# A stick-breaking attention whose causal mask moves from VectorE into the logits

## The chip, the cores and the metric

The kernel runs on one core of a Trainium2 chip. The metric is the device time of one execution in microseconds, as the median of several runs. The core has a matrix engine (TensorE, in the profile PE for matmuls and PEld for the loading of their stationary operand), VectorE (DVE), ScalarE (ACT), GpSimd (POOL), SyncE (SP) and 16 DMA engines. The engines run their own instruction streams in order and meet at semaphores.

## The reference

One residual block over 16 meta tokens and 512 tokens of width 1024, in float32. A normalised input is projected; a gated convolution and an attention of 8 heads of 64 are mixed by two gates and projected back; then a retrieval layer (PEER) picks 128 of 16384 single-neuron experts for each token, and a last norm follows. What matters here is the attention:

```python
z = jnp.einsum('bhqd,bhkd->bhqk', qb, kb) * scale
past = s_pos < t_pos
log_one_minus = jnp.where(past, jax.nn.log_sigmoid(-z), 0.0)
suffix = lax.cumsum(log_one_minus, axis=3, reverse=True) - log_one_minus
a = jnp.where(past, jnp.exp(jax.nn.log_sigmoid(z) + suffix), 0.0)
out = jnp.einsum('bhqk,bhkd->bhqd', a, vb)
```

A key that is not strictly in the past of its query has the weight zero, and adds nothing to the sum over the keys behind it.

## The kernel before, in words

Tokens stand in tiles of 128. A query tile f (0 to 3) sees f + 2 blocks of 128 keys (the first block holds the meta tokens, with zeros ahead of them). The logits are kept transposed, keys on partitions and queries along the row, one block of 128 x 128 for each key block; only the last block, the diagonal one, holds keys that are not past.

For each head, five steps follow one another:

- TensorE, `logits`: f + 2 matmuls of 64 rows (L1089), into PSUM.
- ScalarE, `attn`: Abs, Exp and Ln in a row over all blocks, the softplus without its linear part. VectorE, `attn`: one operation adds the maximum of logit and zero (L838), a second multiplies the diagonal block by the 0/1 mask `past` (L840), so that a key that is not past has softplus zero.
- TensorE, `attn`: a triangle of minus ones times each block (L1101), and minus ones for the blocks behind (L1106), both added into the same PSUM as the logits. After that PSUM holds the logarithm of the weights.
- VectorE, `sums`: the minimum of the diagonal block and zero (L849), since an entry that is not past could be large; ScalarE, `weights_of`: one exponential over the other blocks, a second over the diagonal one; VectorE, `weights_of`: the diagonal block times `past` again (L856).
- TensorE, `values`: f + 2 matmuls with the values (L1120); ScalarE, `attended`, copies the result out.

The steps of three heads are laid into one another: in the step n of `attention`, head n is at its logits and softplus, head n-1 at its weights, head n-2 at its values. Query tile 0 runs alone, in `first_front`, with the projections of the block between the heads (`proj`, L1075), as long as there are any: heads 6 and 7 have none. After it come the gates (`gate_units`, L1144). From then on an expert batch runs in each step: four rows of 128 tokens are gathered by GpSimd from the table (L550), VectorE takes their dot products (L971) and makes coefficients, ScalarE writes them on diagonals, and TensorE adds the value halves by matmuls with these diagonals (L1289); a few rows a batch are added by VectorE instead (L995). Query tile 1 runs in the batches 6 to 15 of the first token tile; tiles 2 and 3 in the last seven batches of the first and the first eleven of the second. The search for the next token tile's experts (`topk`) goes on VectorE in quarters, one in each batch.

The order on each engine is the order in which `step`, `attention` and `first_front` call the phases of that engine, and nothing overtakes. A gather waits until its slot, one of ten (fourteen later), was freed by TensorE's or VectorE's use of the row in it.

Of the kernel before, what the change touches and what calls it, by code (L numbers as in the profile page):

```python
# [22 lines left out]
ALU = mybir.AluOpType  # L23
ACT = mybir.ActivationFunctionType
AX_X = mybir.AxisListType.X

P = 128
# [11 lines left out]
SEL = HEADS * TOPK  # L39
EPS = 1e-6  # L40
NEG = -3.0e38
GELU_A = 0.044715
GELU_B = 1.5957691216057308

# [50 lines left out]
def hybrid_block(nc, xT, x, g1, cw, g2, gf, sk, weights, table, out):  # L95
    with ExitStack() as ctx:
        def sb(name, shape, dt=F32):
            return ctx.enter_context(nc.sbuf_tensor(name, shape, dt))
# [5 lines left out]
        ident = sb("ident", [P, P])  # L104
        neg_ones = sb("neg_ones", [P, P])
        neg_tri = sb("neg_tri", [P, P])
        past = sb("past", [P, P])
        iota16 = sb("iota16", [P, TOPK])
        eps = sb("eps", [P, 1])
        g1_sb = sb("g1_sb", [P, DC])  # L110
# [55 lines left out]
        coef = sb("coef", [P, 2, BATCH])  # L166
        diag = sb("diag", [P, 2 * BATCH, P])
        ones = diag[:, 0, :]

        pf = ctx.enter_context(nc.psum_tensor("pf", [P, 4, 512], F32))  # L170
        px = ctx.enter_context(nc.psum_tensor("px", [P, D], F32))
# [18 lines left out]
        ln_ready = sem("ln_ready")  # L190
        sp_ready = sem("sp_ready")
        tri_mm = sem("tri_mm")
        mn_ready = sem("mn_ready")
        ex_ready = sem("ex_ready")
        at_ready = sem("at_ready")
        o_mm = sem("o_mm")
        o_ev = sem("o_ev")
        gate_mm = sem("gate_mm")
# [112 lines left out]
        def attention(n, units, f, before, after, batch):  # L311

            stages = [(h,) if 0 <= h < SB_HEADS else () for h in (n, n - 1, n - 2)]
            for phase, part in (("values", stages[2]), ("logits", stages[0]), ("proj", units)):
                before.get(phase, nothing)(f, part)
            batch()
            for phase, part in (("values", stages[2]), ("sums", stages[1]), ("logits", stages[0]),
                                ("weights", stages[1]), ("proj", units)):
                after.get(phase, nothing)(f, part)

        def first_front(before, after):
# [43 lines left out]
        def step(j, b, batch, before, after):  # L365
# [23 lines left out]
            if j == 0 and b < PAIR_AT:  # L389
                halves = HALVES.get(b, ())  # L390
                if b == PRIME_AT:
                    before.get("prime", nothing)(1)
                if b == NORM_AT:
                    before.get("norm", nothing)(1)
                if b == FOLD_AT:
                    before.get("fold", nothing)(j)
                if b in GATES:
                    before.get("gate units", nothing)(1, GATES[b])
                    before.get("gates", nothing)(1, GATES[b])
                if b in OUTS:  # L400
                    before.get("out", nothing)(1, OUTS[b])
                if 6 <= b < PRIME_AT:
                    attention(b - 6, halves, 1, before, after, one_batch)
                else:
                    before.get("proj", nothing)(1, halves)
                    one_batch()
                    after.get("proj", nothing)(1, halves)
                if b in GATES:
                    after.get("gate units", nothing)(1, GATES[b])
                    after.get("gates", nothing)(1, GATES[b])  # L410
                if b == FOLD_AT:
                    after.get("root", nothing)(1)
                if b == NORM_AT:
                    after.get("norm", nothing)(1)
            elif j < 2:

                n = NBATCH * j + b - PAIR_AT
                stages = [((2 + m // SB_HEADS, (m % SB_HEADS,)) if 0 <= m < 2 * SB_HEADS else (2, ()))
                          for m in (n, n - 1, n - 2)]
                before.get("values", nothing)(*stages[2])  # L420
                before.get("logits", nothing)(*stages[0])
                if j == 1:
                    if b == NORM_AT:
                        before.get("pair norm", nothing)()
                    if b == FOLD_AT:
                        before.get("fold", nothing)(j)
                    for d in PAIR_GATES.get(b, ()):
                        before.get("pair gates", nothing)(d)
                    if b in PAIR_BRANCHES:
                        before.get("pair branches", nothing)(PAIR_BRANCHES[b])  # L430
                    if b in PAIR_OUTS:
                        before.get("pair out", nothing)(PAIR_OUTS[b])
                one_batch()
                after.get("values", nothing)(*stages[2])
                after.get("sums", nothing)(*stages[1])
                after.get("logits", nothing)(*stages[0])
                after.get("weights", nothing)(*stages[1])
                if j == 1:
                    if b == 3:
                        after.get("residual", nothing)()  # L440
                    for d in PAIR_GATES.get(b, ()):
                        after.get("pair gates", nothing)(d)
                    if b in PAIR_BRANCHES:
                        after.get("pair branches", nothing)(PAIR_BRANCHES[b])
                    if b in PAIR_OUTS:
                        after.get("pair out", nothing)(PAIR_OUTS[b])
                    if b == FOLD_AT:
                        after.get("pair root", nothing)()
                    if b == NORM_AT:
                        after.get("pair norm", nothing)()  # L450
            else:
                one_batch()
# [74 lines left out]
        def _(pool):  # L527
# [2 lines left out]
                                    pattern=[[-1, P]], channel_multiplier=1)  # L530
            nc.gpsimd.affine_select(out=neg_tri[:], in_=neg_ones[:], compare_op=ALU.is_ge, fill=0.0, base=0,
                                    pattern=[[-1, P]], channel_multiplier=1)
            nc.gpsimd.affine_select(out=past[:], in_=ones, compare_op=ALU.is_gt, fill=0.0, base=0,
                                    pattern=[[1, P]], channel_multiplier=-1)
            nc.gpsimd.iota(iota16[:], pattern=[[1, TOPK]], base=0, channel_multiplier=0,
                           allow_small_or_imprecise_dtypes=True).then_inc(s_masks, 1)
# [26 lines left out]
        def _(eng):  # L563
# [87 lines left out]
            def weights_of(f, heads):  # L651

                nk = f + 2
                for h in heads:
                    e = h % 2
                    last = sp[:, e, (nk - 1) * P:nk * P]

                    eng.wait_ge(mn_ready, SB_HEADS * f + h + 1)
                    activation(sp[:, e, 0:(nk - 1) * P], logit_banks(f, h)[:, 0:(nk - 1) * P], ACT.Exp)
                    activation(last, last, ACT.Exp).then_inc(ex_ready, 1)  # L660

            def attended(f, heads):

# [125 lines left out]
        def _(eng):  # L789
# [42 lines left out]
            def attn(f, heads):  # L832

                nk = f + 2
                for h in heads:
                    s = sp[:, h % 2, 0:nk * P]
                    eng.wait_ge(ln_ready, SB_HEADS * f + h + 1)
                    link(dve.scalar_tensor_tensor(out=s, in0=logit_banks(f, h)[:, 0:nk * P], scalar=0.0, in1=s,  # L838
                                                  op0=ALU.max, op1=ALU.add))
                    dve.tensor_tensor(diagonal(f, h), diagonal(f, h), past[:], ALU.mult).then_inc(sp_ready, 1)  # L840

            def diagonal(f, h):
                return sp[:, h % 2, (f + 1) * P:(f + 2) * P]

            def sums(f, heads):
                for h in heads:
                    eng.wait_ge(tri_mm, SB_HEADS * f + h + 1)

                    dve.tensor_scalar(diagonal(f, h), logit_banks(f, h)[:, (f + 1) * P:(f + 2) * P], 0.0, None,  # L849
                                      ALU.min).then_inc(mn_ready, 1)  # L850

            def weights_of(f, heads):

                for h in heads:
                    eng.wait_ge(ex_ready, SB_HEADS * f + h + 1)
                    dve.tensor_tensor(diagonal(f, h), diagonal(f, h), past[:], ALU.mult).then_inc(at_ready, 1)  # L856

            def gates(f, d):

# [144 lines left out]
            def last(j):  # L1004
# [3 lines left out]
                                         op0=ALU.mult, op1=ALU.mult).then_inc(out_ready, 1)  # L1008

            dve.memset(neg_ones[:], -1.0)  # L1010
            dve.memset(ones, 1.0).then_inc(s_fill, 1)
            dve.memset(eps[:], EPS)
            dve.memset(hT[:, :, 0:PAD], 0.0)
# [4 lines left out]
            eng.wait_ge(taps_in, 16 * 2)  # L1018
            program(batch,
                    before={"norm": norm, "pair norm": pair_norm},  # L1020
                    after={"head": head, "proj": proj, "logits": attn, "sums": sums, "weights": weights_of,
                           "gates": gates, "topk": topk, "tile": scale_out, "end": last,
                           "pair branches": pair_branches})

# [2 lines left out]
        def _(eng):  # L1027
# [52 lines left out]
            def logits(f, heads):  # L1080

                nk = f + 2
                for h in heads:
# [4 lines left out]
                    for m in range(nk):  # L1088
                        ins = mm(logit_banks(f, h)[:, m * P:(m + 1) * P], kT[r, h // 2, m * P:(m + 1) * P],  # L1089
                                 qT[r, h // 2, col(f):col(f) + P],  # L1090
                                 start=(m % 4 == 0), stop=False, skip_group_check=True)
                    ins.then_inc(z_mm, 1)

            def attn(f, heads):
# [15 lines left out]
            def values(f, heads):  # L1110

                nk = f + 2
                for h in heads:
                    e = h % 2
                    r = slice(64 * e, 64 * e + 64)
                    if h >= 2 or f > 2:
                        eng.wait_ge(o_ev, SB_HEADS * f + h - 1)
                    eng.wait_ge(at_ready, SB_HEADS * f + h + 1)
                    for m in range(nk):
                        ins = mm(px[r, 0:P], v[:, m, 64 * h:64 * h + 64], sp[:, e, m * P:(m + 1) * P],  # L1120
                                 start=(m == 0), stop=(m == nk - 1))
# [231 lines left out]
```

## Time and profile before

| | |
|---|---|
| median of 3 runs | 1692.52 us (1690.72 to 1696.7) |
| the profiled execution | 1694.93 us, its span 1693.2 us |
| TensorE busy (matmul) | 1516.3 us, 90% |
| VectorE busy | 1199.0 us, 71% |
| ScalarE busy | 343.7 us, 20% |
| GpSimd busy | 636.8 us, 38% |
| bytes moved | 647.16 MB, 382 GB/s in the mean |
| mean granted TensorE clock | 0.959 of full speed |

The span is the time from the first to the last instruction on the chip; the execution's time holds a little more. The busy share of an engine is a mean over stages with different limits, so it doesn't tell what a change in one stage is worth. [...] A float32 matmul is recorded as two matmuls with a load each, so "x4" on TensorE means two. [...]

### The profile page before, as it was taken

The page shows a single profiled execution, that of the slowest core. Times are in us where ns is not written, and L with a number is a line of the kernel's source. Part 1 is how long each engine was busy: PE and PEld are TensorE (multiplying, and loading weights), DVE is VectorE, ACT ScalarE, POOL GpSimd, SP SyncE. Part 2 cuts the span into 40 slices and gives each one's busy share as a digit, 9 for nine tenths or more (in the row PEclk, how much of TensorE's full clock was granted, in tenths as well). Part 3 has the DMA queues.
Part 4 walks back from the last instruction along what each step waited for, and adds up shares of the span by engine and source line. Part 5 has one row for each costly group of instructions (what it writes and reads, how often), then busy time and mean ns, then how long its engine had stood idle before and what let it go on. Part 6 is the DMA issues. An engine that isn't in the chain of part 4 may idle for free.

```text
span 1693.2 us, 17676 instructions
## 1 busy us (share of the span) xinstructions
PE 1516.3 (90%) x5988; PEld 928.8 (55%) x5988; DVE 1199.0 (71%) x3408; ACT 343.7 (20%) x988; POOL 636.8 (38%) x520
## 2 busy tenths in 40 slices
PE   8998899999998999999989998889987787878786
PEld 7887566656664666677767554445542333333332
DVE  0302877987756778888788677777777777777774
ACT  1312112221112333332111212111111111111111
POOL 0000333333422343433434345545555545444440
PEclk9999999999998999999999999999999899899989
DMA  8457999989999999999999999999999999999994
GB/s 301 173 197 263 376 405 384 388 336 367 422 420 421 417 366 356 390 346 408 421 421 421 408 417 421 421 421 421 420 422 422 421 420 420 421 419 415 414 414 176
DMA packets 91594, 647.16 MB, mean 382 GB/s; under 512 B 10224, under 2 KB 12272, under 8 KB 13552
## 3 DMA queue, kind: packets, MB, share of 16 engines
q0 software_dynamic: 73728, 536.90, 77.4%
q1 hardware_dynamic: 15584, 103.37, 15.6%
q10 hardware_dynamic: 2192, 5.77, 0.9%
q8 instruction: 47, 0.77, 0.2%
q14 instruction: 43, 0.35, 0.1%
HBM read 643.90 MB, written 2.10 MB: 382 GB/s over the span
## 4 chain that ended last, share of the span: by engine, by line
PE 54%; DMA 29%; DVE 11%; ACT 2%; issue 2%; POOL 2%; DVEq 0%; POOLq 0%; ACTq 0%
PE py L1289 23%; DMA rows<-table,idx 22%; DMA front<-table,idx 6%; PE pf L1075 6%; DVE rows L971 4%; PE px L1253 3%; PE pf L1144 3%; PE pf L1194 2%; PE pf L1067 2%; PE pf L1106 2%; PE pf L1208 2%; PE pf L1089 2%; PE px L1120 2%; PE pf L1155 1%; PE pf L1101 1%
## 5 line engine op out<-in xcount | busy, mean ns | idle before, releaser
L550 POOL DMA_INDIRECT rows<-table,idx x440 | 545.0, 1239 | 927.5 <-PE py L1289 621.7
L1289 PE MATMUL py<-rows,diag 128*128 128x512 f32 x1460 | 698.7, 631 | 116.2 <-ACT diag L568 116.2
L1289 PEld LDWEIGHTS py<-rows,diag 128*128 128x128 f32 x1460 | 287.6, 202 | 486.8 <-issue 325.7
L971 DVE CUSTOM_DVE_ANT_0 rows<-rows,h 128x1024 f32<-128x1024 f32 x348 | 411.3, 1222 | 95.9 <-DMA rows<-table,idx 94.9
L568 ACT ACTIVATE g_exp<-g_arg 128x4 f32<-128x4 f32 x128 | 26.2, 205 | 898.7 <-DVE g_arg L980 898.7
L1289 PE MATMUL py<-front,diag 128*128 128x512 f32 x288 | 135.4, 621 | 26.7 <-ACT diag L568 26.7
L568 ACT ACTIVATE diag<-ident,coef 128x128 f32<-128x128 f32 x437 | 141.7, 391 | 83.0 <-DVE coef L984 81.7
L1075 PE MATMUL pf<-front,wring 128*128 128x144 f32 (+1 forms) x640 | 148.0, 389 | 2.5 <-DVE front L800 2.5
L971 DVE CUSTOM_DVE_ANT_0 rows<-rows,front 128x1024 f32<-128x1024 f32 x92 | 110.2, 1223 | 40.5 <-DMA rows<-table,idx 40.2
L550 POOL DMA_INDIRECT front<-table,idx x72 | 90.8, 1260 | 89.7 <-PE py L1289 55.3
L1075 PEld LDWEIGHTS pf<-front,wring 128*128 128x128 f32 x640 | 99.6, 190 | 44.1 <-issue 3.7
L1289 PEld LDWEIGHTS py<-front,diag 128*128 128x128 f32 x288 | 55.7, 199 | 102.2 <-issue 64.1
L995 DVE SCALAR_TENSOR_TENSOR h<-rows,coef,h 128x1024 f32<-128x1024 f32 x73 | 93.8, 1285 | 2.6
L1253 PEld LDWEIGHTS px<-h2T,wring 128*128 128x128 f32 x640 | 75.1, 194 | 4.6 <-issue 3.8
L1253 PE MATMUL px<-h2T,wring 128*128 128x128 f32 x640 | 75.7, 277 | 0.0
L838 DVE SCALAR_TENSOR_TENSOR sp<-pf,sp 128x256 f32<-128x256 f32 (+3 forms) x32 | 19.9, 622 | 64.6 <-ACT sp L568 64.6
L568 ACT ACTIVATE front<-pf 128x256 f32<-128x256 f32 (+4 forms) x51 | 27.0, 533 | 176.4 <-PE pf L1075 73.1
L1144 PEld LDWEIGHTS pf<-front,wring 128*128 128x128 f32 x512 | 60.1, 197 | 2.7 <-issue 2.7
L1144 PE MATMUL pf<-front,wring 128*128 128x128 f32 x512 | 60.5, 280 | 0.0
L568 ACT ACTIVATE sp<-sp 128x128 f32<-128x128 f32 (+5 forms) x114 | 57.4, 504 | 2.6
L1194 PE MATMUL pf<-front,wring 128*128 128x256 f32 x256 | 56.6, 380 | 0.0
L568 ACT ACTIVATE sp<-pf 128x512 f32<-128x512 f32 (+3 forms) x72 | 35.7, 496 | 101.6 <-PE pf L1144 58.0
(162 smaller groups left out, 1498.2 us busy)
## 6 DMA issues: line engine op xcount, KB each, us to landing
wring<-weights SPq DMA_DIRECT2D x96, 1024.0 KB, 8.7
rows<-table,idx POOLq DMA_INDIRECT x440, 16.4
x<-x ACTq DMA_DIRECT2D x4, 512.0 KB, 7.3
front<-xT ACTq DMA_DIRECT2D x1, 1536.0 KB, 8.0
front<-table,idx POOLq DMA_INDIRECT x72, 21.0
sk_sb<-sk SPq DMA_DIRECT2D x1, 1024.0 KB, 18.9
out<-x ACTq DMA_DIRECT2D x2, 512.0 KB, 5.9
out<-h ACTq DMA_DIRECT2D x2, 512.0 KB, 7.7
```

Source lines behind the costliest of these rows:

```text
L550: nc.gpsimd.indirect_dma_start(out=row_of(SEL * j + at), out_offset=None, in_=table, in_offset=bass.IndirectOffsetOnAxis(ap=idx[:, j % 2, ...
L568: return nc.scalar.activation(*a, **k)
L971: ins = dve.tensor_tensor_reduce(out=row[:, 0:D], in0=row[:, 0:D], in1=h2_of(j), scale=1.0, scalar=0.0, op0=ALU.mult, op1=ALU.add, accum_o ...
L995: dve.scalar_tensor_tensor(out=acc, in0=row, scalar=coef[:, u, s:s + 1], in1=acc, op0=ALU.mult, op1=ALU.add).then_inc(acc_done, 1)
L1067: ins = mm(two_banks(u)[:, t // 2, 256 * (t % 2):256 * (t % 2) + 256], hT[:, c, P * t:P * t + P], w[:, c, :], start=(c == 0), stop=(c == D ...
L1075: ins = mm(two_banks(u)[:, half, 0:n], w[:, c, half * P:(half + 1) * P], hT[:, c, lo(g):lo(g) + n], start=(c == 0), stop=(c == DC - 1))
L1089: ins = mm(logit_banks(f, h)[:, m * P:(m + 1) * P], kT[r, h // 2, m * P:(m + 1) * P], qT[r, h // 2, col(f):col(f) + P], start=(m % 4 == 0) ...
L1106: ins = mm(logit_banks(f, h)[:, 0:m * P].rearrange("p (m n) -> p m n", n=P), neg_ones[:], src, start=False, stop=True, skip_group_check=True)
L1144: ins = mm(pf[:, 0, (2 * k + half) * P:(2 * k + half + 1) * P], w[:, c, half * P:(half + 1) * P], h_tile(f)[:, c, :], start=(c == 0), stop ...
L1194: ins = mm(pf[:, d % 2, 256 * half:256 * half + 256], w[:, c, half * P:(half + 1) * P], hT[:, c, P:3 * P], start=(c == 0), stop=(c == DC - 1))
L1253: ins = mm(query_bank(f, h)[:, t * P:(t + 1) * P], w[:, c, t * P:(t + 1) * P], h2T[:, c, :], start=(c == 0), stop=(c == DC - 1))
L1289: ins = mm(py[:, 512 * half:512 * half + 512], diag[:, BATCH * u + s, :], row[:, D + 512 * half:D + 512 * half + 512], start=False, stop=F ...
```

## The change

The mask becomes part of the logits. A constant `hide` of 128 x 128 holds zero where a key is past and -1e30 elsewhere; TensorE adds it to the diagonal block by one more matmul with the identity, as the last of `logits`. Softplus of such an entry is zero, and so is the exponential of its sum. So the two products with `past` and the minimum are dropped, with their semaphores, and one exponential takes all blocks straight from PSUM. The phase `sums` is gone; `weights` now stands ahead of `logits`, so ScalarE makes the weights of head n-1 before the softplus of head n. At the start VectorE fills one more tile with zeros, from which `hide` is made.

```diff
-            for phase, part in (("values", stages[2]), ("sums", stages[1]), ("logits", stages[0]),
-                                ("weights", stages[1]), ("proj", units)):
+            for phase, part in (("values", stages[2]), ("weights", stages[1]), ("logits", stages[0]),
+                                ("proj", units)):
...
-                after.get("sums", nothing)(*stages[1])
+                after.get("weights", nothing)(*stages[1])
                 after.get("logits", nothing)(*stages[0])
-                after.get("weights", nothing)(*stages[1])
...
-            nc.gpsimd.affine_select(out=past[:], in_=ones, compare_op=ALU.is_gt, fill=0.0, base=0,
+            nc.gpsimd.affine_select(out=hide[:], in_=zeros, compare_op=ALU.is_gt, fill=HIDE, base=0,
...
-                    eng.wait_ge(mn_ready, SB_HEADS * f + h + 1)
-                    activation(sp[:, e, 0:(nk - 1) * P], logit_banks(f, h)[:, 0:(nk - 1) * P], ACT.Exp)
-                    activation(last, last, ACT.Exp).then_inc(ex_ready, 1)
+                    eng.wait_ge(tri_mm, SB_HEADS * f + h + 1)
+                    activation(sp[:, h % 2, 0:nk * P], logit_banks(f, h)[:, 0:nk * P], ACT.Exp).then_inc(ex_ready, 1)
...
-                    link(dve.scalar_tensor_tensor(out=s, in0=logit_banks(f, h)[:, 0:nk * P], scalar=0.0, in1=s,
-                                                  op0=ALU.max, op1=ALU.add))
-                    dve.tensor_tensor(diagonal(f, h), diagonal(f, h), past[:], ALU.mult).then_inc(sp_ready, 1)
...
-                    dve.tensor_scalar(diagonal(f, h), logit_banks(f, h)[:, (f + 1) * P:(f + 2) * P], 0.0, None,
-                                      ALU.min).then_inc(mn_ready, 1)
...
-                    dve.tensor_tensor(diagonal(f, h), diagonal(f, h), past[:], ALU.mult).then_inc(at_ready, 1)
+                    dve.scalar_tensor_tensor(out=s, in0=logit_banks(f, h)[:, 0:nk * P], scalar=0.0, in1=s,
+                                             op0=ALU.max, op1=ALU.add).then_inc(sp_ready, 1)
...
+            dve.memset(zeros, 0.0)
             dve.memset(ones, 1.0).then_inc(s_fill, 1)
...
+                    ins = mm(logit_banks(f, h)[:, (nk - 1) * P:nk * P], ident[:], hide[:],
+                             start=False, stop=False, skip_group_check=True)
                     ins.then_inc(z_mm, 1)
...
-                    eng.wait_ge(at_ready, SB_HEADS * f + h + 1)
+                    eng.wait_ge(ex_ready, SB_HEADS * f + h + 1)
```

On TensorE, at the last head of query tile 0, where no projection is left, this stood in a row before (`front` holds queries, keys and values, `px` and `pf` are PSUM):

```order
L1120 MATMUL px<-sp,front 64x128 x2
L1089 MATMUL pf<-front 128x128 x2
L1101 MATMUL pf<-sp,neg_tri 128x128 x2
L1106 MATMUL pf<-sp,neg_ones 128x128
L1120 MATMUL px<-sp,front 64x128 x2
L1144 MATMUL pf<-front,wring 128x128 x32
```

And this stands there now:

```order
L1101 MATMUL px<-sp,front 64x128 x2
L1068 MATMUL pf<-front 128x128 x2
L1071 MATMUL pf<-hide,ident 128x128
L1082 MATMUL pf<-sp,neg_tri 128x128 x2
L1087 MATMUL pf<-sp,neg_ones 128x128
L1101 MATMUL px<-sp,front 64x128 x2
L1125 MATMUL pf<-front,wring 128x128 x32
```

One matmul has come between the logits and the triangle, ahead of the signal that ScalarE waits for.

On VectorE, in a step of query tile 1 between a quarter of the search and the convolution, before (`sp` is the softplus, later the weights; L815 to L822 are the convolution, which waits for a copy by ScalarE):

```order
L924 CAST topf<-topi 128x32
L849 TENSOR_SCALAR sp<-pf 128x128
L838 SCALAR_TENSOR_TENSOR sp<-pf,sp 128x384
L840 TENSOR_TENSOR sp<-sp,past 128x128
L856 TENSOR_TENSOR sp<-sp,past 128x128
L815 COPY cu<-carry 128x2
```

And now:

```order
L902 CAST topf<-topi 128x32
L833 SCALAR_TENSOR_TENSOR sp<-pf,sp 128x384
L810 COPY cu<-carry 128x2
L811 TENSOR_TENSOR cu<-front 128x384
L814 COPY carry<-cu 128x2
```

Three operations on the diagonal block have gone, and the addition of the linear part is followed at once by the convolution or, in other steps, by the next batch's dot products.

## Rows read from the trace of the kernel before

**Rows 1.** The head of the page: span, busy time and share of each engine.
```profile
span 1693.2 us, 17676 instructions
...
PE 1516.3 (90%) x5988; PEld 928.8 (55%) x5988; DVE 1199.0 (71%) x3408; ACT 343.7 (20%) x988; POOL 636.8 (38%) x520
```

**Rows 2.** Busy us (count) of PE, PEld, DVE, ACT, POOL by stretch; PEclk, DMA share, GB/s.
```profile
77.00:88.00 11.00, 6.69 (x32) 5.13 (x31) 2.49 (x9) 4.06 (x15) 0.00 (x0) 0.70 0.27 92
88.00:97.00 9.00, 9.00 (x66) 8.88 (x66) 0.29 (x1) 0.39 (x3) 0.00 (x0) 0.80 0.00 0
97.00:104.00 7.00, 5.23 (x35) 4.06 (x34) 0.71 (x2) 2.01 (x4) 0.00 (x0) 1.00 0.81 300
...
310.00:357.00 47.00, 47.00 (x208) 30.46 (x207) 43.59 (x114) 11.52 (x31) 17.58 (x14) 1.00 0.94 380
357.00:369.00 12.00, 9.04 (x38) 6.38 (x38) 11.43 (x29) 3.16 (x11) 4.21 (x4) 0.86 0.96 367
...
540.00:590.00 50.00, 50.00 (x195) 29.25 (x196) 36.75 (x114) 18.06 (x47) 18.88 (x16) 0.94 1.01 420
590.00:780.00 190.00, 190.00 (x888) 127.08 (x887) 156.00 (x432) 62.88 (x161) 77.78 (x60) 1.00 0.95 367
780.00:860.00 80.00, 80.00 (x352) 60.88 (x351) 67.37 (x163) 15.93 (x39) 29.33 (x25) 1.00 1.01 421
900.00:1680.00 780.00, 655.47 (x1919) 324.98 (x1917) 589.79 (x1757) 134.05 (x447) 367.69 (x294) 0.94 0.99 412
```

**Rows 3.** Waits of GpSimd from 285 to 430 us: total us, times, longest us.
```profile
POOL rows L550 <- PE py L1289: 85.4, 18, 13.7
```

**Rows 4.** The chain of waits in query tile 0: start us, us, what.
```profile
75.96 0.44 PE pf L1101 x4
...
77.21 0.65 PE pf L1089 x4
...
81.60 1.17 PE pf L1089 x4
...
87.60 9.24 PE pf L1144 x64
...
108.16 7.14 PE pf L1144 x64
```

**Rows 5.** TensorE's instructions in order of time; in brackets its wait and the releaser.
```profile
80.00 0.71 PE L1101 MATMUL pf<-sp,neg_tri 128*128 128x128 f32 x4 [2.15 <-DVE sp L840]
...
99.19 1.10 PE L1133 MATMUL px<-x,ident 128*128 128x512 f32 x2 [1.77 <-issue]
...
309.26 0.94 PE L1101 MATMUL pf<-sp,neg_tri 128*128 128x128 f32 x6 [1.49 <-DVE sp L840]
...
358.12 3.70 PE L1289 MATMUL py<-rows,diag 128*128 128x512 f32 x8 [0.90 <-ACT diag L568]
363.88 1.01 PE L1101 MATMUL pf<-sp,neg_tri 128*128 128x128 f32 x6 [2.06 <-DVE sp L840]
```

**Rows 6.** The chain of waits in query tiles 2 and 3.
```profile
553.31 1.09 PE pf L1089 x8
...
708.04 1.11 PE pf L1101 x10
...
761.05 1.24 PE px L1120 x10
```

**Rows 7.** Groups by line and shape: busy us, mean ns of one, idle before.
```profile
L1101 PEld LDWEIGHTS pf<-sp,neg_tri 128*128 128x128 f32 x224 | 29.7, 194 | 20.5 <-DVE sp L840 10.8 <-issue 9.6
```

**Rows 8.** The chain of waits in query tile 1, on VectorE.
```profile
308.12 0.29 DVE sp L849
...
308.91 0.29 DVE sp L840
309.20 0.20 DVE sp L856
```

**Rows 9.** ScalarE's first activation, in order of time.
```profile
5.24 0.44 ACT L568 ACTIVATE x<-front 128x288 f32<-128x288 f32 x1 [3.14 <-DMA front<-xT]
```

More of the change, by code:

```diff
@@ L41 @@
 NEG = -3.0e38
+HIDE = -1.0e30
 GELU_A = 0.044715
@@ L106, in hybrid_block @@
         neg_tri = sb("neg_tri", [P, P])
-        past = sb("past", [P, P])
+        hide = sb("hide", [P, P])
         iota16 = sb("iota16", [P, TOPK])
@@ L168, in hybrid_block @@
         ones = diag[:, 0, :]
+        zeros = diag[:, 1, :]
         pf = ctx.enter_context(nc.psum_tensor("pf", [P, 4, 512], F32))
@@ L192, in hybrid_block @@
         tri_mm = sem("tri_mm")
-        mn_ready = sem("mn_ready")
         ex_ready = sem("ex_ready")
-        at_ready = sem("at_ready")
         o_mm = sem("o_mm")
@@ L654, in weights_of @@
                 for h in heads:
-                    e = h % 2
-                    last = sp[:, e, (nk - 1) * P:nk * P]
-                    eng.wait_ge(mn_ready, SB_HEADS * f + h + 1)
-                    activation(sp[:, e, 0:(nk - 1) * P], logit_banks(f, h)[:, 0:(nk - 1) * P], ACT.Exp)
-                    activation(last, last, ACT.Exp).then_inc(ex_ready, 1)
+                    eng.wait_ge(tri_mm, SB_HEADS * f + h + 1)
+                    activation(sp[:, h % 2, 0:nk * P], logit_banks(f, h)[:, 0:nk * P], ACT.Exp).then_inc(ex_ready, 1)
             def attended(f, heads):
@@ L837, in attn @@
                     eng.wait_ge(ln_ready, SB_HEADS * f + h + 1)
-                    link(dve.scalar_tensor_tensor(out=s, in0=logit_banks(f, h)[:, 0:nk * P], scalar=0.0, in1=s,
-                                                  op0=ALU.max, op1=ALU.add))
-                    dve.tensor_tensor(diagonal(f, h), diagonal(f, h), past[:], ALU.mult).then_inc(sp_ready, 1)
[L842 to L847, printed above, removed]
-                    dve.tensor_scalar(diagonal(f, h), logit_banks(f, h)[:, (f + 1) * P:(f + 2) * P], 0.0, None,
-                                      ALU.min).then_inc(mn_ready, 1)
-            def weights_of(f, heads):
-                for h in heads:
-                    eng.wait_ge(ex_ready, SB_HEADS * f + h + 1)
-                    dve.tensor_tensor(diagonal(f, h), diagonal(f, h), past[:], ALU.mult).then_inc(at_ready, 1)
+                    dve.scalar_tensor_tensor(out=s, in0=logit_banks(f, h)[:, 0:nk * P], scalar=0.0, in1=s,
+                                             op0=ALU.max, op1=ALU.add).then_inc(sp_ready, 1)
             def gates(f, d):
@@ L1020, in _ @@
                     before={"norm": norm, "pair norm": pair_norm},
-                    after={"head": head, "proj": proj, "logits": attn, "sums": sums, "weights": weights_of,
+                    after={"head": head, "proj": proj, "logits": attn,
                            "gates": gates, "topk": topk, "tile": scale_out, "end": last,
```

## The prediction

> **What bounds the kernel now.** First the head of the page: the span is 1693.2 us and the profiled execution took 1694.93, so 1.7 us lie around the span; TensorE is busy for 90% of it, VectorE for 71% [rows 1]. The median of the runs shown is 1692.52, 2.4 below the profiled one. I make the sum as a difference against the profiled execution and set it on the median.
>
> Shares over the whole span say little here, so the next view was the table of stretches [rows 2]. It splits the kernel. From 900 us on the DMA engines are busy 0.99 of the time and the kernel waits for expert rows; nothing of the change runs there. What happens before counts in full, though, if it delays the gathers: GpSimd may only ask for a row when TensorE has freed the slot, and between 285 and 430 us it waited 85.4 us for that [rows 3]. So time lost or won by TensorE before about 860 us, in stretches where the DMA share is below one, comes out at the end. Attention runs in three such places.
>
> Query tile 0 (41 to 97 us) runs alone, before any expert row. The chain of waits is TensorE throughout [rows 4]: six heads with a projection between them that hides everything else, then heads 6 and 7 with nothing to hide behind. [...]
>
> Query tile 1 (about 260 to 400 us) runs between expert batches. Here VectorE is the late engine: 43.59 us busy of 47 [rows 2], and TensorE stood three times, 1.49, 0.90 and 2.06 us, for the softplus or for the diagonals that VectorE's coefficients feed [rows 5]. After the last one the granted clock fell again, a mean of 0.86 in 357 to 369 us.
>
> Query tiles 2 and 3 (553 to 762 us, [rows 6]) run between batches too, but TensorE is back to back: from 590 to 780 us busy for 190.00, VectorE for 156.00, DMA share 0.95 [rows 2].
>
> **The change, part by part.**
>
> *The added matmul.* One of 128 columns a head, 32 in all. [...] Bounds: 0 (if it fills a wait) and 0.61, when its two weight loads of 194 ns [rows 7] lie beside nothing (2 x 0.194 + 0.22). I take 0.22, the nearest row. [...]
>
> In heads 6 and 7 of tile 0 the matmul is not in a stream; the logits group of two takes 0.65 [rows 4] against 0.44 for the triangle's, so the step between row counts is 0.21, and it now comes before the wait: 0.22 + 0.21 = 0.43.
>
> *The three VectorE operations.* Start to start on VectorE's own chain they take 0.29 (minimum), 0.29 (product after softplus) and 0.20 (product after the exponential): 0.78 a head [rows 8]. Of these only the middle one, with 0.04 for its signal, lies between the logits and the triangle: 0.33 off TensorE's wait. The rest counts only where VectorE is late, in tile 1.
>
> *One exponential instead of two, and ahead of the next head's logits on ScalarE.* ScalarE is busy for 11.52 of 47 us in tile 1 [rows 2], and the moved activation needs only the sums, which TensorE finished a step earlier: cost 0. If that cover went, the softplus of the next head would come up to one activation later; that is a rival below.
>
> *One more fill at the start.* It delays the masks of GpSimd, but ScalarE waits 3.14 us for the first load there [rows 9]: 0.
>
> Now the sum by place.
>
> Tile 0: heads 0 to 5 lie in the stream, 6 x 0.22 = +1.32. Head 6 took 77.21 to 81.60 = 4.39; now 4.39 + 0.43 - 0.33 = 4.49. What the clock does decides the rest. TensorE's wait shrinks from 2.15 to 2.15 - 0.33 = 1.82. In this trace the clock fell after 2.15 and after 2.06, and stayed up after 1.49 and after 1.77 (the line at 99.19, granted clock 1.00 in 97 to 104) [rows 2, 5]. 1.82 is nearer to 1.77, so I take it to stay up. Then head 7 costs 4.49 too instead of 6.00 (81.60 to 87.60), and the gate projection 7.14 as in its later copies instead of 9.24 [rows 4]. From 77.21 to its end: before 4.39 + 6.00 + 9.24 = 19.63, after 4.49 + 4.49 + 7.14 = 16.12, -3.5. Tile 0 in all: -2.2.
>
> Tile 1: the waits sum to 4.45 us. TensorE gets 8 x 0.22 = 1.76 more work, so at the third wait (seven heads in) VectorE must be 4.45 - 1.54 = 2.9 us earlier to be no longer late; it saves 0.78 x 6 before it, 4.7, and at the first wait it needs 1.49 - 0.44 = 1.05 and has 0.78 + 0.29 + 0.29 = 1.36. So the waits go, and what is late next is TensorE itself. With no wait the fall of the clock goes too: 12 us x (1 - 0.86) = 1.7. Together -4.45 - 1.7 + 1.76 = -4.4.
>
> Tiles 2 and 3: 16 x 0.22 = +3.5, with nothing to hide it. VectorE's 16 x 0.78 buy nothing.
>
> Sum: -2.2 - 4.4 + 3.5 = -3.1 us. On the profiled execution 1691.8; on the median 1692.5 - 3.1 = 1689.4.
>
> **The rivals.**
>
> *The clock falls in tile 0 all the same.* For it: 1.82 lies between a wait that left the clock up and one that did not, and two such waits follow each other. Against it: the nearer of the two left it up. Then head 7 is 6.00 + 0.86 - 0.33 = 6.53, the gates stay at 9.24, tile 0 is 1.3 + 0.1 + 0.5 = +1.9 and the sum +1.0: 1693.5.
>
> *The waits of tile 1 stay.* ScalarE now does the previous head's exponential before the next head's softplus, VectorE waits for that, and TensorE after it. For it: the order on ScalarE does change. Against it: ScalarE stands most of this stretch. The added matmuls then hide in the waits and tile 1 gives 0: -2.2 + 3.5 = +1.3, 1693.8.
>
> *The matmuls of tiles 2 and 3 cost nothing at the end,* because the DMA engines, at 0.95 there, catch up afterwards. Against it: 0.95 is not saturated, so a gather asked for later lands later. For it: the share is 1.01 on either side (540 to 590 and 780 to 860 us), with rows in store [rows 2]. Then -6.6: 1685.9.
>
> *Weight loads in the open (slower).* One mechanism, the 0.61 above, at the 30 heads that lie in a stream: 30 x (0.61 - 0.22) = +11.7, sum +8.6: 1701.1. It decides from a price of about 0.32 a matmul, where the sum is zero, and shows as slower from 0.49. For it: the switch between row counts does cost 0.21. Against it: the triangle group, above. [...]
>
> *It doesn't do what it says.* If the masked logits were not cleared, the work and its time would be the same; this rival has no time of its own.
>
> **How the numbers follow.** Forecast 0.45, clock falls 0.16, waits stay 0.10, tiles 2 and 3 free 0.20, loads in the open 0.09. About 0.3% (5 us) is what a measurement of this kernel can tell from no change. Faster by more, below 1687.4: most of the free case (0.17) and the lower quarter of the forecast (0.13), 0.30. Slower by more, above 1697.6: the loads (0.08) and the upper tails of the two cases near 1693.6 (0.04), 0.12. Within: 0.58. The forecast's own range is 1686.5 to 1692.5; the range that takes in the cases on both sides, without the loads, is 1684.5 to 1695.
>
> **What would show it.** In the profile after: TensorE with no wait for the softplus in 300 to 365 us, and a granted clock of 1.00 there; in tile 0 two waits of about 1.8 us and the clock up through the gates, the first gate projection at 7.1; a logits group with the added matmul 0.22 longer in tiles 2 and 3, and the batches of that stretch, counted from its start, some 3 us later at its end. Wrong would be: waits of 2 us or more in tile 1, a first gate projection of 9 us, or more than 0.3 us for an added matmul in a stream.

## The result, and the profile after

The change makes the kernel slower by a little: 1697.15 us against 1695.18, medians of 22 runs each, ratio 1.0014 [1.0008, 1.0020], that is +2.4 us [1.4, 3.4]. The forecast was 1689.4, a gain of 3.1, with a range to 1695. Of the 7.8 us between forecast and median, 2.7 are the base, since the three runs shown ahead had a median of 1692.52 and the 22 have 1695.18; the rest is the difference itself, which has the wrong sign. The +2.4 lies inside the 0.3% which the prediction took as the limit of a measurement, but the 22 runs of either kernel tell it apart from nothing.

The profiled execution of the kernel after took 1697.72 us; its span is 2.8 us longer than before [rows 1].

```profile
span 1696.0 us, 17678 instructions
...
PE 1520.5 (90%) x6052; PEld 935.3 (55%) x6052; DVE 1176.0 (69%) x3313; ACT 341.6 (20%) x956; POOL 636.2 (38%) x520
```

TensorE has 64 records more (32 matmuls of two), VectorE 95 operations fewer and 23 us less to do, ScalarE 32 activations fewer. What left VectorE and ScalarE is larger than what came to TensorE, and still the time rose; so the places must be read one by one. A mark that both kernels pass is VectorE's first dot product of a batch. These are the ones of the batches 25 and 45 (counted from 0), first of before, in order of time with start and duration:

```profile
541.76 1.23 DVE L971 CUSTOM_DVE_ANT_0 rows<-rows,h 128x1024 f32<-128x1024 f32 x1
...
792.21 1.22 DVE L971 CUSTOM_DVE_ANT_0 rows<-rows,h 128x1024 f32<-128x1024 f32 x1
```

and of after:

```profile
539.38 1.23 DVE L949 CUSTOM_DVE_ANT_0 rows<-rows,h 128x1024 f32<-128x1024 f32 x1
...
793.85 1.23 DVE L949 CUSTOM_DVE_ANT_0 rows<-rows,h 128x1024 f32<-128x1024 f32 x1
```

After is 2.4 us ahead at batch 25 and 1.6 behind at batch 45. With the other marks, all from the two profiled executions, start to start; the differences are those of the unrounded times:

| stretch | before | after | difference | forecast |
|---|---|---|---|---|
| start to the first head's logits | 41.7 | 43.0 | +1.3 | 0 |
| tile 0: first logits to the last matmul of the first gate projection | 54.9 | 56.4 | +1.5 | -2.2 |
| from there to batch 6 | 164.9 | 164.2 | -0.7 | 0 |
| tile 1: batch 6 to batch 18 | 174.4 | 169.6 | -4.8 | -4.4 |
| batch 18 to batch 25 | 105.8 | 106.1 | +0.3 | 0 |
| tiles 2 and 3: batch 25 to batch 45 | 250.4 | 254.5 | +4.0 | +3.5 |
| batch 45 to the end | 901.0 | 902.1 | +1.2 | 0 |

Tile 1 and tiles 2 and 3 come out close to the forecast, tile 0 does not. The stretches of after that answer to [rows 2] (busy us and count of PE, PEld, DVE, ACT, POOL, then granted clock, DMA share, GB/s):

```profile
79.00:91.00 12.00, 8.35 (x37) 6.44 (x36) 1.27 (x3) 3.68 (x11) 0.00 (x0) 0.65 0.27 87
91.00:101.00 10.00, 9.23 (x72) 8.54 (x70) 0.00 (x0) 1.79 (x5) 0.00 (x0) 0.91 0.08 11
...
101.00:108.00 7.00, 6.00 (x38) 4.82 (x39) 1.14 (x3) 0.88 (x2) 0.00 (x0) 1.00 0.69 286
...
300.00:365.00 65.00, 65.00 (x285) 41.80 (x284) 60.04 (x150) 17.43 (x47) 27.77 (x22) 1.00 0.96 390
...
590.00:780.00 190.00, 190.00 (x904) 128.22 (x903) 145.02 (x390) 61.27 (x144) 70.84 (x59) 1.00 0.93 360
```

In tile 1 TensorE is busy for all of 65 us at a clock of 1.00, where it stood three times before [rows 5]. In tiles 2 and 3 it is as full as before, VectorE has 11 us less to do, and the DMA share went from 0.95 to 0.93: TensorE is alone at the bound there. In tile 0 the clock fell: 0.65 over 12 us and 0.91 over 10 make (1 - 0.65) x 12 x 2 + (1 - 0.91) x 10 x 2 = 10.2 us at a clock of 0.50. (The record of the granted clock in the ten traces holds 1.00 and 0.50 and nothing else, so a value between is the mean of a stretch with both.) The same sum over [rows 2] gives 10.2 for before. The chain of waits through heads 6 and 7 (start us, us, what):

```profile
79.86 0.64 PE pf L1068 x4
80.50 0.43 PE pf L1071 x2
...
82.74 1.22 PE pf L1082 x4
...
85.44 1.15 PE pf L1068 x4
86.58 0.74 PE pf L1071 x2
...
89.14 1.22 PE pf L1082 x4
...
91.83 7.82 PE pf L1125 x64
```

and TensorE's own rows at the two waits, with the wait in brackets, and at the one behind the gates:

```profile
82.74 1.22 PE L1082 MATMUL pf<-sp,neg_tri 128*128 128x128 f32 x4 [1.83 <-DVE sp L833]
...
89.14 1.22 PE L1082 MATMUL pf<-sp,neg_tri 128*128 128x128 f32 x4 [1.83 <-DVE sp L833]
...
102.00 1.95 PE L1114 MATMUL px<-x,ident 128*128 128x512 f32 x4 [1.77 <-issue]
```

The wait is 1.83 where the prediction had 1.82, twice; before it was 2.15 [rows 5]. But the triangle behind the first one takes 1.22, against 0.71 before [rows 5]: the clock fell at once, a little earlier than before, where the first triangle still took 0.71. Head 6 takes 79.86 to 85.44 = 5.58, head 7 6.39 and the gate projection 7.82: 19.79 us where before took 19.63 and the forecast said 16.12. With 6 x 0.22 for the heads ahead of them that is the +1.5. Behind the wait of 1.77 at 102.00 the clock stays up, as it did before.

### The profile page after: what moved, and what is told of

Same layout as the page of the kernel before. It is cut to its first block, busy times and chain, and to the rows that moved or that the text cites. A ratio compares the mean times of both kernels' runs of the same rounds, so it can differ in the third digit from the quotient of the medians.

```text
span 1696.0 us, 17678 instructions
## 1 busy us (share of the span) xinstructions
PE 1520.5 (90%) x6052; PEld 935.3 (55%) x6052; DVE 1176.0 (69%) x3313; ACT 341.6 (20%) x956; POOL 636.2 (38%) x520
## 4 chain that ended last, share of the span: by engine, by line
PE 62%; DMA 27%; DVE 6%; POOL 2%; ACT 2%; issue 1%; POOLq 0%; DVEq 0%; ACTq 0%
PE py L1270 25%; DMA rows<-table,idx 22%; PE pf L1054 8%; DMA front<-table,idx 5%; PE px L1234 4%; PE pf L1125 3%; PE pf L1175 2%; DVE rows L949 2%; PE pf L1087 2%; PE pf L1046 2%; POOL rows L549 2%; PE pf L1068 2%; PE px L1101 2%; PE px L1205 2%; PE pf L1189 2%; PE pf L1082 2%
## 5 line engine op out<-in xcount | busy, mean ns | idle before, releaser
L1270 PE MATMUL py<-rows,diag 128*128 128x512 f32 x1460 | 691.7, 626 | 112.9 <-ACT diag L567 112.9
L949 DVE CUSTOM_DVE_ANT_0 front<-front 128x1024 f32<-128x1024 f32 x36 | 43.3, 1225 | 18.6 <-DMA front<-table,idx 18.5
```

Source lines behind the costliest of these rows:

```text
L949: ins = dve.tensor_tensor_reduce(out=row[:, 0:D], in0=row[:, 0:D], in1=h2_of(j), scale=1.0, scalar=0.0, op0=ALU.mult, op1=ALU.add, accum_o ...
L1270: ins = mm(py[:, 512 * half:512 * half + 512], diag[:, BATCH * u + s, :], row[:, D + 512 * half:D + 512 * half + 512], start=False, stop=F ...
```

## The experiments

The open questions were whether the three places add up to the whole, whether the clock or the matmul itself makes tile 0 dearer, and whether the cost in tiles 2 and 3 is the matmul. In the experiments `IN_LOGITS` lists the tiles whose mask is added by TensorE. The other tiles are masked by VectorE as before, in the same three operations, but from the new constant:

```diff
+                    if f in IN_LOGITS:
+                        ins = mm(logit_banks(f, h)[:, (nk - 1) * P:nk * P], ident[:], hide[:],
+                                 start=False, stop=False, skip_group_check=True)
...
-                    dve.tensor_tensor(diagonal(f, h), diagonal(f, h), past[:], ALU.mult).then_inc(sp_ready, 1)
+                    dve.scalar_tensor_tensor(out=diagonal(f, h), in0=hide[:], scalar=0.0, in1=diagonal(f, h),
+                                             op0=ALU.is_equal, op1=ALU.mult).then_inc(sp_ready, 1)
```

**The change in one place at a time.** In tile 0 alone:

```diff
+IN_LOGITS = (0,)
```

> The change in query tile 0 alone; in tiles 1 to 3 VectorE masks as before, by one operation that compares the new constant with zero and multiplies. Theory 'by place': tile 0 loses because the clock falls there with or without the change, so its added matmuls show in full: +1.5 us (6 x 0.22 in the stream, little in heads 6 and 7). Rival 'start': the loss comes from what lies before the first head (in the profile after, the first head starts 1.3 us later than before), which each of these kernels has too: +2 here, and likewise in the two other tile runs. Rival 'clock by chance': the clock in heads 6 and 7 falls in some executions and not in others, and more seldom with the change: between -2 and +1.5, with two clusters of times.

Measured: 1696.46 us, ratio 1.0013 [1.0002, 1.0024], +2.2 us. TensorE's waits and the gates in order of time, and the clock of that stretch:

```profile
80.82 0.71 PE L1127 MATMUL pf<-sp,neg_tri 128*128 128x128 f32 x4 [1.83 <-DVE sp L855]
...
85.22 0.71 PE L1127 MATMUL pf<-sp,neg_tri 128*128 128x128 f32 x4 [1.83 <-DVE sp L855]
...
86.67 9.04 PE L1173 MATMUL pf<-front,wring 128*128 128x128 f32 x64
```

```profile
76.00:86.00 10.00, 6.34 (x44) 5.11 (x42) 1.27 (x3) 4.04 (x11) 0.00 (x0) 1.00 0.29 105
86.00:97.00 11.00, 10.29 (x74) 9.67 (x72) 0.00 (x0) 1.76 (x4) 0.00 (x0) 0.84 0.02 4
```

The waits are the same 1.83, yet here the clock held through both heads and fell in the gates, for (1 - 0.84) x 11 x 2 = 3.5 us. So what follows a wait of 1.83 is not the same in each execution. In this profiled execution tile 0 took 54.4 us, less than the 54.9 of before; that the change in tile 0 is a loss rests on the eleven runs, whose interval is [0.3, 4.1].

In tile 1 alone:

```diff
+IN_LOGITS = (1,)
```

> The change in query tile 1 alone, the other tiles masked by VectorE. Theory 'by place': TensorE's three waits there go with the fall of the clock behind them, less 8 added matmuls: -4.4 us, no wait for the softplus between 300 and 365 us. Rival 'start': -2.5. Rival 'tile 1 is worth little' (the gain shown in one profile is made up for later by the transfers): 0.

Measured: 1690.16 us, ratio 0.9979 [0.9967, 0.9991], -3.6 us. What is left of TensorE's waits between 290 and 420 us (total us, times, longest us):

```profile
PE pf L1127 <- DVE sp L855: 0.2, 1, 0.2
```

Batch 6 to batch 18 takes 170.0 us, against 174.4 before. The waits of tile 1 go, as forecast.

In tiles 2 and 3 alone:

```diff
+IN_LOGITS = (2, 3)
```

> The change in query tiles 2 and 3 alone, the others masked by VectorE. Theory 'by place': 16 added matmuls of 0.22 us on an engine that is back to back: +3.5 us. Rival 'start': +5.5. Rival 'transfers catch up': 0.

Measured: 1697.40 us, ratio 1.0019 [1.0008, 1.0029], +3.2 us. Sixteen matmuls that replace VectorE's work cost what 16 x 0.22 says. Where the 0.22 comes from stands in the chain. First after, then this kernel, one head of tile 3:

```profile
701.79 1.31 PE pf L1068 x10
703.10 0.42 PE pf L1071 x2
703.51 5.15 PE py L1270 x12
```

```profile
698.75 1.31 PE pf L1112 x10
700.06 0.42 PE pf L1116 x2
700.47 5.15 PE py L1318 x12
```

and a head of before:

```profile
712.99 1.31 PE pf L1089 x10
714.30 5.35 PE py L1289 x12
```

The mask's matmul takes 0.42, but the group behind it 5.15 and not 5.35: the 0.20 of the step from 64 to 128 rows moves from the one to the other, and 0.22 stays. The three parts add up to +2.2 - 3.6 + 3.2 = +1.8 us, where the whole change has +2.4 [1.4, 3.4]; each part alone is uncertain by about 2 us.

**The change in no tile.** A control for the other operation on VectorE and the longer start, and a test of the rival that the +1.3 at the start belongs to the change:

```diff
+IN_LOGITS = ()
```

> Control for the runs by tile: the change in no tile, VectorE masks everywhere, but by the operation of those runs (compare the new constant with zero and multiply), and with their extra fill at the start. If these two cost nothing, 0 us against before. Rival 'start': +2, the loss of the change without any of it.

Measured: 1693.02 us, ratio 0.9992 [0.9983, 1.0001], that is -1.4 us [-2.9, 0.2]: no loss. The other operation on VectorE may be worth something, though, and the parts measured by tile hold it in the tiles that they leave to VectorE. The first head starts at 43.20 us here and at 41.08 in the kernel with the change in tile 0, both with the additional fill; so the start varies from one execution to the next, and the fill doesn't make it. The control showed something else, in tile 1:

```profile
364.57 0.94 PE L1127 MATMUL pf<-sp,neg_tri 128*128 128x128 f32 x6 [2.06 <-DVE sp L860]
```

```profile
355.00:368.00 13.00, 9.99 (x45) 6.15 (x44) 12.18 (x31) 3.35 (x11) 4.21 (x4) 1.00 0.98 376
```

The wait is the 2.06 of before [rows 5], and the clock stayed up behind it, where before it fell to a mean of 0.86 [rows 2]. Batch 6 to batch 18 takes 171.9 us here and in the kernel with the change in tiles 2 and 3, and 174.4, 174.0 and 173.8 in the three other kernels whose tile 1 is unchanged, where the clock did fall.

**TensorE kept at work through the waits of tile 0.** To hold the clock, seven matmuls without use stand behind the logits of heads 6 and 7, into columns of PSUM that nobody reads:

```diff
+                    if f == 0 and h >= 6:
+                        for _ in range(7):
+                            mm(px[:, 512:640], ident[:], neg_tri[:], start=True, stop=True)
```

With the mask on VectorE in all tiles:

> The control, and in heads 6 and 7 of query tile 0 seven matmuls of 128 columns more after the logits (ident times the triangle, 1.54 us in a stream), into PSUM that nobody reads, so that TensorE's wait of 2.15 us is mostly filled. Theory 'the waits of tile 0 bring the clock down': it stays up to the end of the first gate projection, which then takes 7.1 us, and the time falls by the price of the clock there, 2 to 3.5 us. Rival 'the clock falls there by chance or for the work ahead of it': no change of the clock, 0 us.

Measured: 1690.38 us, ratio 0.9978 [0.9968, 0.9988], -3.7 us, and 2.6 under the control, inside the 2 to 3.5 expected. With the whole change:

> The change in all tiles with the same seven filling matmuls in heads 6 and 7 of tile 0. This sets up the clock that the prediction took for granted. If only the clock was wrong in it, the result is what it forecast: -3.1 us against before, and some 4 to 5 us under the change as it is. If the clock in tile 0 doesn't matter: +2.

Measured: 1693.89 us, ratio 0.9998 [0.9989, 1.0007], -0.3 us [-1.9, 1.2]; the change without them had +2.4. So the clock in tile 0 matters, but the -3.1 that this run expected did not come. TensorE in order of time, the change with the seven:

```profile
79.66 1.73 PE L1121 MATMUL px<-neg_tri,ident 128*128 128x128 f32 x14
...
81.64 0.71 PE L1130 MATMUL pf<-sp,neg_tri 128*128 128x128 f32 x4 [0.26 <-DVE sp L855]
...
86.05 0.71 PE L1130 MATMUL pf<-sp,neg_tri 128*128 128x128 f32 x4 [0.26 <-DVE sp L855]
...
87.49 7.41 PE L1176 MATMUL pf<-front,wring 128*128 128x128 f32 x64
```

Its stretch, and that of the kernel with the mask on VectorE:

```profile
77.00:88.00 11.00, 10.47 (x79) 8.97 (x78) 1.27 (x3) 4.44 (x13) 0.00 (x0) 1.00 0.28 95
```

```profile
77.00:88.00 11.00, 10.20 (x78) 8.83 (x77) 2.83 (x10) 4.34 (x15) 0.00 (x0) 1.00 0.28 94
```

The clock is 1.00 in both. Tile 0, from the first logits to the last matmul of the first gate projection, takes 52.7 us with the mask in the logits and 51.2 with the mask on VectorE. So at a held clock the mask costs tile 0 +1.5, which is the prediction's own 6 x 0.22 + 2 x 0.10; and 52.7 is the 54.9 - 2.2 that it forecast. The arithmetic of the head was right, and the gain over the 54.9 of before is the clock's alone.

**The mask in bfloat16.** If the 0.22 is the price of a float32 matmul, another type may take it away. Zero and -1e30 need no precision; the tensor in PSUM stays float32:

```diff
+IN_LOGITS = (0, 1, 2, 3)
...
-        past = sb("past", [P, P])
+        hide = sb("hide", [P, P], mybir.dt.bfloat16)
+        ident_h = sb("ident_h", [P, P], mybir.dt.bfloat16)
...
+                        ins = mm(logit_banks(f, h)[:, (nk - 1) * P:nk * P], ident_h[:], hide[:],
+                                 start=False, stop=False, skip_group_check=True)
```

> The change in all tiles, but with the mask constant and the identity that carries it in bfloat16, so that the added matmul is one pass in place of the float32 ones (zero and -1e30 need no more). If the added matmul costs by its passes, 0.05 to 0.1 us instead of 0.22, then the 30 in the stream give back 30 x 0.12 to 0.17 = 3.6 to 5.1 us against the change: -1.5 to -3 against before. If it costs by its place (a turn between kinds of matmul), it gives back nothing: +2.

Measured: 1690.56 us, ratio 0.9978 [0.9967, 0.9989], -3.7 us [-5.6, -1.9], somewhat more than was expected. A head of tile 3 in the chain:

```profile
694.07 1.31 PE pf L1115 x10
695.38 0.16 PE pf L1119
695.54 5.21 PE py L1321 x12
```

1.31 + 0.16 + 5.21 = 6.68 against 6.66 before and 6.88 in float32: the mask costs 0.02 us a head. The page counts 6020 matmul records, one a head more than the 5988 of before, where the float32 mask added two. The 0.05 to 0.1 us that the expectation reckoned with was the author's estimate, and no run shows it: the group takes 0.16, and the one behind it 0.14 less than before. Batch 25 to batch 45 takes 250.0 us, 250.4 before. Tile 0 keeps its waits and its fall of the clock (54.8 us).

**The two together:** the bfloat16 mask and the seven matmuls in heads 6 and 7.

> The change with the mask in bfloat16 (its added matmul measured at 0.02 us net in a stream) and the filling matmuls in tile 0. If the two gains add up: -4.2 (bfloat16 run) less 2 to 3.5 = -6 to -8 us against before. If the filling gains nothing: -4.

Measured: 1688.47 us, ratio 0.9968 [0.9959, 0.9978], -5.4 us [-6.9, -3.7], faster than both kernels. Filling gains 1.7 us on the bfloat16 mask, less than the 2 to 3.5 expected. The stretch of tile 0:

```profile
79.00:90.00 11.00, 10.58 (x83) 9.37 (x84) 0.85 (x2) 4.12 (x12) 0.00 (x0) 1.00 0.22 88
```

Tile 0 takes 51.0 us, batch 6 to batch 18 168.7, batch 25 to batch 45 250.0: the first two are the least of all ten kernels, and in the last only the control (249.8) and the filled kernel with the mask on VectorE (247.6) had less.

## Why the prediction was wrong, step by step

**The step that failed** is in tile 0: "1.82 is nearer to 1.77, so I take it to stay up." The wait came out at 1.83, and the clock fell, in all three kernels that have this wait without the added matmuls (after, the change in tile 0 alone, the bfloat16 mask). The trace of before does not bear the step out. It holds a wait that the prediction left out, 1.89 us ahead of 524.23, and the clock fell behind it:

```profile
524.23 6.25 PE L1289 MATMUL py<-rows,diag 128*128 128x512 f32 x10 [1.89 <-ACT diag L568]
```

```profile
525.00:529.00 4.00, 4.00 (x6) 1.54 (x5) 2.66 (x4) 1.55 (x5) 0.94 (x1) 0.57 1.02 422
```

With it 1.82 lies about midway between a wait that left the clock up and one that did not. Besides, the length of the wait was the wrong thing to sort by. Two waits of 2.15 in the kernel with the change in tiles 2 and 3 were followed by only (1 - 0.84) x 11 x 2 = 3.5 us at a clock of 0.50, two of 1.83 in after by 10.2; and 2.06 or 2.07 in tile 1 was followed by a fall in three profiled executions and by none in two. The prediction sorted single waits of one execution by length and read a bound between 1.77 and 2.06 out of them. What TensorE did around the waits differs too: the 1.77 follows a gate projection of 64 records without a gap, the 1.83 stands twice, in after with 4.6 us between them. Which of this decides was not tried. That a fuller TensorE held the clock in tile 0 is shown: in the three filled kernels, whose waits are 0.40, 0.26 and 0.21, it held, and in the seven others it fell.

So the -3.5 for heads 6 and 7 was not there. The prediction had this outcome as its first rival, +1.9 for tile 0; the profile has +1.5, the kernel with the change there alone +2.2. The rival's other terms were unlike the trace (head 6 was slower, 5.58 for 4.49, the gates faster, 7.82 for 9.24), and only their sum agreed.

**The price of the clock in before** was mis-sized as well. The filled change holds the clock in tile 0 and still comes to -0.3 [-1.9, 1.2], not to the -3.1. The prediction read that price from one execution, and a dear one: with the mask on VectorE and nothing filled, tile 0 took 54.9, 53.3, 52.8 and 54.9 us in four profiled executions, with 10.2, 6.8, 3.5 and 10.2 us at a clock of 0.50. Against their mean of 53.95 the 52.7 gains 1.2 and not 2.2. With the -3.6 of tile 1 and the +3.2 of tiles 2 and 3 that makes -1.6, inside the interval; what remains up to -0.3 is open.

**Tile 1** was right in its mechanism and in the size for this execution: no wait is left in 300 to 365 us, the clock is 1.00, and the stretch is 4.8 us shorter for 4.4 forecast. What was mis-sized over many runs is the clock's 1.7 in it. It was read from one execution as if every one had it; where the clock held with the mask on VectorE the stretch is 171.9, so that the change then gains 2.2 and not 4.8. Over many runs the gain is 3.6. The rival that the waits stay, for the sake of the order on ScalarE, is refuted.

**Tiles 2 and 3** were right: +3.5 forecast, +3.2 measured alone. Batch 25 to batch 45 takes 253.2 to 254.5 us in the three profiled executions with the float32 mask there, and 247.6 to 250.7 in the five with the mask on VectorE. The rival that these matmuls cost nothing at the end, since the DMA engines catch up, is refuted by the same run: no time is given back behind batch 45 (901.0 before, 900.8 with the change there alone, 902.1 after).

**Weight loads in the open** are refuted. The price is 0.22, made of 0.42 for the group and 0.20 less for the next, and not 0.61. The 0.61 was the author's estimate, from loads of 194 ns [rows 7] with nothing beside them. The loads cost nothing that the chain shows: the two of the mask's matmul take 189 ns each in the median (L1071 of after), 0.38 together, which is more than the 0.22 that the matmul adds with them. The 0.22 taken for a stream is in the rows as well: at a granted clock of 1.00 two matmuls of the triangle take 0.44 [rows 4] and five 1.11 [rows 6], while four loads of 194 ns alone would be 0.78.

**ScalarE and the start** at 0: nothing in the runs speaks against it. The +1.3 at the start of the profiled execution and the +1.2 behind batch 45 are in no row of the sum. The first varies without the change (43.20 in the control). The last stretch is 902.1 to 903.5 us in the four kernels with the mask in all logits and 900.8 to 901.5 in the others, but for the filled kernel with the mask on VectorE, which has 903.7; no run tells what makes it vary.

By place: tile 0 +2.2, tile 1 -3.6, tiles 2 and 3 +3.2, together +1.8, for -3.1 forecast. Tile 0 makes up 4.4 of the difference, tile 1 0.8, and -0.3 falls to tiles 2 and 3. The whole change has 0.6 more than the sum, which is inside the intervals.

## What to carry to other kernels

Work taken from an engine that waits and given to the one that is always busy was paid in full here: 16 x 0.22 us in tiles 2 and 3 for 11 us of VectorE that nobody waited for; so move such work only where the giver is late (tile 1), or make it nearly free on the taker (bfloat16: 0.02). A gain that rests on the clock staying up should not be read from the length of one gap in one trace; count it as uncertain in both directions, in the kernel before as well, or hold the clock by filling the gap, which was worth 1.7 to 2.7 us here for a few lines.

## What the runs showed of the hardware

- The clock behind the same work and the same waits differs between executions. With the waits of tile 0 at 1.83 the stretch at a clock of 0.50 was 10.2, 10.2 and 3.5 us in the three kernels that have them, and with 2.15 it was 10.2, 6.8, 3.5 and 10.2 in four. It began in the wait ahead of the first triangle (after, at 82.5 us), behind that triangle (the bfloat16 mask, at 80.4), or only in the gates (the change in tile 0 alone, at 87.0).
- A bfloat16 matmul of 128 columns, laid between a float32 group of 64 rows and one of 128, adds 0.02 us to the chain, where the float32 one adds 0.22.
- The kernel's start varies without the mask having part in it: the first logits come between 41.08 and 43.28 us over the ten profiled executions. In the stretch from 10 to 15 us TensorE got through 29 matmul records before and 18 after, in the same busy time, while the rows show a granted clock of 1.00 for both. First before, then after:

```profile
10.00:15.00 5.00, 3.69 (x29) 3.72 (x30) 2.32 (x8) 0.62 (x2) 0.00 (x0) 1.00 1.00 420
```

```profile
10.00:15.00 5.00, 3.62 (x18) 3.65 (x19) 2.32 (x8) 0.69 (x2) 0.00 (x0) 1.00 1.00 414
```

The column's 1.00 is no reading there: the trace's record of the clock begins only at 9.6 us in before and at 14.3 in after. In after the matmul records come twice as densely from there on:

```profile
12.00:14.25 2.25, 2.25 (x11) 2.25 (x11) 1.19 (x5) 0.00 (x0) 0.00 (x0) 1.00 1.01 426
14.35:16.60 2.25, 2.25 (x21) 2.25 (x20) 0.00 (x0) 0.00 (x0) 0.00 (x0) 1.00 1.01 406
```

So at the start of after TensorE came to the denser rate 4.7 us later than in before, if the beginning of the record marks it there as well. In the change in tile 0 alone, whose record begins at 8.5 us, a group of four matmul records (L1068) takes 1.17 us ahead of it and 0.65 behind. In the three profiled executions where the record begins at 14.3 to 14.7 us the first logits come at 43.0 to 43.3, in the seven where it begins at 8.5 to 10.6 they come at 41.1 to 41.9. Why this comes later in some executions is open.
